# Six adaptive-modulation parts: weighted sums on GpSimd, partition sums on TensorE

## The edit

Six of the eight parts of the attentions (x = 0, 1, 2, 6, 7, 8) are computed in another way. GpSimd multiplies each chunk of 128 x 1024 weights by its column of silu(c), in place in the ring, and adds it to the single buffer `ada_sum`, waiting for each instruction before the next. TensorE waits for the sum and adds up its partitions with four matmuls by ones. Part 0 is taken up behind job 6 of the diff projections, part 1 behind job 10, part 2 at step 2 of the attention (parts 3 and 4 stay matmuls, at steps 4 and 7); in NSA, parts 6, 7 and 8 are taken up at steps 3, 7 and 11 in place of 1, 5 and 9. The slots of these parts are counted by GpSimd in a semaphore of their own, `pool_used`; the order of the loads in the ring is unchanged.

```diff
-ADA_STEP = {"diff": (0, 1, 2, 3, 7), "nsa": (1, 5, 9)}
-ADA_X = {"diff": 0, "nsa": 6}
+ADA_DIFF, ADA_NSA = 5, 3
+ADA_AFTER = {6: 0, 10: 1}
+ADA_STEP = {"diff": (2, 4, 7), "nsa": (3, 7, 11)}
+POOL_X = (0, 1, 2, 6, 7, 8)
+ADA_X = {"diff": 2, "nsa": 6}
...
+        def await_free(sp, n):
+
+            if n in pool_slots:
+                sp.wait_ge(S("pool_used"), pool_slots.index(n) + 1)
+            else:
+                sp.wait_ge(S("slot_used"), used(n))
...
+        ada_sum = extra[:, 0:1024]
...
                 if n >= RING:
-                    sp.wait_ge(S("slot_used"), n - RING + 1)
+                    await_free(sp, n - RING)
...
                     last.then_inc(S(finished(j)[0]), 1)
+                    if j in ADA_AFTER:
+                        ada_pooled(ADA_AFTER[j], 6)
...
+            def ada_pooled(x, bank):
+
+                pe.wait_ge(S("pool_used"), 4 * POOL_X.index(x) + 4)
+                for j in range(4):
+                    last = mmul(ps[32 * j:32 * j + 32, bank, 0:T], K("ones")[:, 0:32], ada_sum[:, T * j:T * j + T],
+                                start=True, stop=True)
+                last.then_inc(S("ada_mm"), 1)
+
             def ada_other(x):
-                ada_part(ADA_FIRST + x, ps[:, o_bank(o_user["ada", x]), 0:T])
+                bank = o_bank(o_user["ada", x])
+                if x in POOL_X:
+                    ada_pooled(x, bank)
+                else:
+                    ada_part(ADA_FIRST + x, ps[:, bank, 0:T])
...
         def _(pool):
-            nc.gpsimd.memset(rowsA[:, :, :], 0.0).then_inc(S("rows_zero"), 1)
+            nc.gpsimd.memset(rowsA[:, :, :], 0.0).then_inc(S("pool_chain"), 1)
+            done = [1]
+
+            def link(ins):
+                ins.then_inc(S("pool_chain"), 1)
+                done[0] += 1
+                pool.wait_ge(S("pool_chain"), done[0])
+
+            pool.wait_ge(S("cpad_ready"), 1)
+            for i, x in enumerate(POOL_X):
+                if i:
+                    pool.wait_ge(S("ada_mm"), i)
+                for k in range(C):
+                    n = ada_slot(ADA_FIRST + x, k // 2)
+                    if k % 2 == 0:
+                        pool.wait_ge(S(f"slot{n % RING}"), 16 * (n // RING + 1))
+                    w = ada_view(n)[:, k % 2, :]
+                    link(nc.gpsimd.tensor_scalar(w if k else ada_sum, w, cpad[:, k, 0:1], None, ALU.mult))
+                    if k:
+                        last = nc.gpsimd.tensor_tensor(ada_sum, ada_sum, w, ALU.add)
+                        if k % 2:
+                            last.then_inc(S("pool_used"), 1)
+                            pool.wait_ge(S("pool_used"), 4 * i + k // 2 + 1)
+                        else:
+                            link(last)
```

More of the change, by code:

```diff
@@ L310, in ada_slot, with pool_reserve, used @@
             return ada_slots[p] + j
+        pool_slots = []
+        def pool_reserve():
+            pool_slots.extend(range(n_slot[0], n_slot[0] + 4))
+            ada_reserve()
+        def used(n):
+            return n + 1 - sum(s < n for s in pool_slots)
+        def await_free(sp, n):
[3 more added lines that the diff above has]
+                sp.wait_ge(S("slot_used"), used(n))
         def ada_view(n):
@@ L373, in out_jobs @@
                         s, need=need, eng="dve") for s in range(4)]
-        for _ in ADA_STEP["diff"]:
-            ada_reserve()
+        for x in range(ADA_DIFF):
+            (pool_reserve if x in POOL_X else ada_reserve)()
         ph["diff_out"] = len(jobs)
@@ L446, in program @@
         nsa_w2 = len(jobs) - 2
-        for _ in ADA_STEP["nsa"]:
-            ada_reserve()
+        for x in range(6, 6 + ADA_NSA):
+            (pool_reserve if x in POOL_X else ada_reserve)()
         ph["nsa_out"] = len(jobs)
@@ L586, in finished @@
         def finished(j):
-            return ("slot_used", jobs[j]["slot"] + 1) if jobs[j]["last"] else ("job_part", part_no[j] + 1)
+            return ("slot_used", used(jobs[j]["slot"])) if jobs[j]["last"] else ("job_part", part_no[j] + 1)
         def evacuated(j):
@@ L965, in load_experts2 @@
                 expert_slots(1, range(0, 2))
-                sp.wait_ge(S("slot_used"), e2_slot[l, 0, 24] + 1)
+                sp.wait_ge(S("slot_used"), used(e2_slot[l, 0, 24]))
                 sp.dma_start(hT[:, 0:2, :], A["p_2"][l, 0].rearrange("(a p) n -> p a n", p=P)).then_inc(S("p_in"), 16)
@@ L1301, in attention @@
                 else:
+                    if name == "diff":
+                        pe.wait_ge(S("ada_evac"), 1 + len(ADA_AFTER))
                     await_need(pe, ("job", ph[{"diff": "diff_out", "mla": "even_out", "gqa": "odd_out"}[name]] - 1))
@@ L1836, in ada_row @@
             def ada_row(x, bank):
-                act.wait_ge(S("slot_used"), ada_slot(ADA_FIRST + x, 3) + 1)
+                if x in POOL_X:
+                    act.wait_ge(S("ada_mm"), POOL_X.index(x) + 1)
+                else:
+                    act.wait_ge(S("slot_used"), used(ada_slot(ADA_FIRST + x, 3)))
                 func(ada_rows[x], ps[:, bank, 0:T], ACT.Copy).then_inc(S("ada_evac"), 1)
@@ L1844, in evacuate @@
                         jobs[j]["evac"](jobs[j]["bank"]).then_inc(S("proj_evac"), 1)
+                    if j in ADA_AFTER:
+                        ada_row(ADA_AFTER[j], 6)
             def squares(n):
@@ L2044, in experts1 @@
                 for g in range(E1_GROUPS):
-                    act.wait_ge(S("slot_used"), n0 + 12 * g + 4)
+                    act.wait_ge(S("slot_used"), used(n0 + 12 * g + 3))
                     func(sg[:, 0:ff], ps[:, 0, 0:ff], ACT.Silu).then_inc(S("e1_sg"), 1)
@@ L2055, in experts1 @@
                         blocks(g + 1)
-                    act.wait_ge(S("slot_used"), n0 + 12 * g + 12)
+                    act.wait_ge(S("slot_used"), used(n0 + 12 * g + 11))
                     for h in range(2):
@@ L2082, in experts2 @@
                         evacuate(span[f"gate{l}"][:2])
-                    act.wait_ge(S("slot_used"), e2_slot[l, i, 31] + 1)
+                    act.wait_ge(S("slot_used"), used(e2_slot[l, i, 31]))
                     func(sg[:, :], psf(0, 2), ACT.Silu).then_inc(S("sg_ready"), 1)
@@ L2092, in experts2 @@
                             func(tail_rows[which], psf(4, 2), ACT.Copy).then_inc(S("tail_rows"), 1)
-                    act.wait_ge(S("slot_used"), e2_slot[l, i, 47] + 1)
+                    act.wait_ge(S("slot_used"), used(e2_slot[l, i, 47]))
                     for h in range(2):
@@ L2123, in _ @@
             act.dma_start(cst[:, 0:N_FIRST], A["consts"][:, 0:N_FIRST]).then_inc(S("consts"), 16)
-            act.wait_ge(S("rows_zero"), 1)
+            act.wait_ge(S("pool_chain"), 1)
             param(rowsA[0:96, 0, :], A["ada_b"].rearrange("l (r c) -> (l r) c", c=P))
@@ L2641, in experts1 @@
                     dve.wait_ge(S("e1_sg"), g0 + g + 1)
-                    dve.wait_ge(S("slot_used"), n0 + 12 * g + 8)
+                    dve.wait_ge(S("slot_used"), used(n0 + 12 * g + 7))
                     if (m, g) in LATE_ROUTER:
```

## The computation

```python
c_act = jax.nn.silu(c)                       # (1, 1024)
for i in range(DEPTH):                       # DEPTH = 2
    mod = c_act @ ada_w[i] + ada_b[i]        # (1, 1024) @ (1024, 6144)
    sh1, sc1, g1, sh2, sc2, g2 = jnp.split(mod[:, None, :], 6, axis=-1)
    h = _rmsnorm(x, norm_g[i, 0]) * (1.0 + sc1) + sh1
    mix = diff_attention(h, ...) if i == 0 else nsa_attention(h, ...)
    x = x + g1 * mix
    h = _rmsnorm(x, norm_g[i, 1]) * (1.0 + sc2) + sh2
    x = x + g2 * hier_moe(h, ...)
```

## The kernel as it stood

| what | before |
|---|---|
| time, median of 3 runs | 2131.33 us (2130.61 to 2134.07) |
| the profiled execution: its time, its span | 2130.7 us, 2128.6 us |
| TensorE (PE) busy | 1711.6 us, 80% of the span |
| VectorE (DVE), ScalarE (ACT) busy | 437.6 us, 407.7 us |
| GpSimd (POOL) busy | 0.6 us |
| chain that ended last | PE 52%, DMA 36%, DVE 5% |
| moved by DMA | 716.14 MB, mean 336 GB/s |
| part matmuls (L1188) | 768 of 12 parts, 379 ns median each, overlapping |

### Its profile

The page is one execution under the profiler, slowest core; times in us unless marked ns, Lnnn a source line. Parts: engine busy times, 40 slices in busy tenths (PEclk is TensorE's granted clock), DMA queues, the critical chain, the costliest instruction groups (busy, mean ns, idle before and its releaser), DMA issues.

```text
span 2128.6 us, 31381 instructions
## 1 busy us (share of the span) xinstructions
PE 1711.6 (80%) x13201; PEld 1058.3 (50%) x13201; DVE 437.6 (21%) x1085; ACT 407.7 (19%) x961; POOL 0.6 (0%) x5
## 2 busy tenths in 40 slices
PE   6999997899999877999996575556899975765656
PEld 5868664567576544586762131211577541322213
DVE  3343210124633101135300010000253200100002
ACT  3041311123523111224121010000233210000001
POOL 0000000000000000000000000000000000000000
PEclk9999999999999999999998787887999998777878
DMA  9878799987636999934699999999926799999996
GB/s 358 273 271 333 291 415 418 370 246 259 215 139 279 391 405 417 318 127 139 227 409 419 421 421 421 421 422 421 364 90 259 281 418 421 421 421 421 421 422 272
DMA packets 186899, 716.14 MB, mean 336 GB/s; under 512 B 28636, under 2 KB 96136, under 8 KB 117896
## 3 DMA queue, kind: packets, MB, share of 16 engines
q1 hardware_dynamic: 186044, 713.61, 85.4%
q10 hardware_dynamic: 716, 0.53, 0.1%
HBM read 826.30 MB, written 1.05 MB: 389 GB/s over the span
## 4 chain that ended last, share of the span: by engine, by line
PE 52%; DMA 36%; DVE 5%; SPq 3%; ACT 2%; issue 2%; ACTq 0%; DVEq 0%
DMA ring<-in_w 27%; PE ps L1043 20%; PE ps L1518 7%; PE ps L1421 6%; DMA ring<-in_moe_w_up 6%; PE ps L1569 2%; PE ps L1020 2%; PE ps L1449 2%; PE ps L1431 2%; PE ps L1188 1%; PE ps L1404 1%; SPq L849 1%; DMA ring<-in_ada_w 1%; DMA ring<-in_moe_w_gate 1%; SPq L915 1%
## 5 line engine op out<-in xcount | busy, mean ns | idle before, releaser
L1518 PE MATMUL ps<-ring,ptb 128*32 128x512 f32 x1904 | 305.6, 796 | 192.7 <-DMA ring<-in_w 180.3
L1518 PEld LDWEIGHTS ps<-ring,ptb 128*32 128x32 f32 x1904 | 79.8, 140 | 404.8 <-issue 390.5
L1421 PE MATMUL ps<-ring,hT 128*32 128x256 f32 x3072 | 192.0, 408 | 50.8 <-DMA ring<-in_moe_w_up 29.2
L1569 PE MATMUL ps<-ring,pb 128*32 128x512 f32 x1024 | 149.2, 733 | 72.5 <-DMA ring<-in_w 71.2
L1421 PEld LDWEIGHTS ps<-ring,hT 128*32 128x32 f32 x3072 | 115.4, 117 | 133.7 <-issue 84.0
L1043 PE MATMUL ps<-xT,ring 128*128 128x256 f32 (+2 forms) x640 | 140.0, 388 | 1.4 <-ACT xT L1871 0.6
L1043 PEld LDWEIGHTS ps<-xT,ring 128*128 128x128 f32 (+2 forms) x640 | 115.0, 187 | 27.2 <-issue 9.0
L1569 PEld LDWEIGHTS ps<-ring,pb 128*32 128x32 f32 x1024 | 40.1, 130 | 173.0 <-issue 168.6
L1043 PE MATMUL ps<-hT,ring 128*128 128x256 f32 x544 | 121.1, 385 | 1.5 <-ACT hT L1871 1.5
L2705 DVE TENSOR_TENSOR kT<-pb,ps 128x1024 f32<-128x1024 f32 x8 | 9.8, 1221 | 512.0 <-ACT pb L2084 512.0
L1043 PEld LDWEIGHTS ps<-hT,ring 128*128 128x128 f32 x544 | 104.7, 194 | 17.0 <-issue 1.9
(11 more groups left out here) (507 smaller groups left out, 1878.0 us busy)
## 6 DMA issues: line engine op xcount, KB each, us to landing
ring<-in_w SPq DMA_DIRECT2D x358, 1024.0 KB
ring<-in_moe_w_gate SPq DMA_DIRECT2D x96, 1024.0 KB
ring<-in_moe_w_up SPq DMA_DIRECT2D x96, 1024.0 KB
ring<-in_moe_w_down SPq DMA_DIRECT2D x96, 1024.0 KB
ring<-in_ada_w SPq DMA_DIRECT2D x48, 1024.0 KB
ring<-in_diff_w_in SPq DMA_DIRECT2D x12, 1024.0 KB
ring<-in_w_o SPq DMA_DIRECT2D x8, 1024.0 KB
ring<-in_ple_gate_w SPq DMA_DIRECT2D x8, 1024.0 KB
```

The costliest lines, as they stand in the source:

```text
L1421: last = mmul(ps[32 * j:32 * j + 32, a, 0:ff], xblk[g % 2][:, k, 32 * j:32 * j + 32], w[j][:, ff * k:ff * k + ff], start=(k == 0), stop=(k ...
L1518: last = mmul(ps[32 * j:32 * j + 32, 2 * a + h, :], xg[:, k, 32 * j:32 * j + 32], w[j][2 * k2 + h], start=(k == 0), stop=(k == C - 1))
L1569: last = mmul(ps[32 * j:32 * j + 32, 6 + h, :], hidT2[:, c, 32 * j:32 * j + 32], w[j][2 * c2 + h], start=(c == 0), stop=(c == C - 1))
```

## Timing with the edit

The edit cost 5.8% of the run time.

The changed kernel takes 2252.92 us (median of 4 runs, 2248.49 to 2255.38) against 2130.97 us for the kernel before: ratio 1.0582, 95% interval 1.0556 to 1.0607, or 122 us more. The prediction was 2189 us, 58 us more: the direction was right, the size less than half of what came.

What follows compares the result with a forecast made beforehand. TensorE was taken to set the pace, waiting in order for GpSimd's serial chains: +30 us in the diff attention, +26 us in NSA, perhaps 2 us of slower clock, +58 us with savings counted in: 2189 us, range 2150 to 2226.

Steps and rivals of the forecast that it cites:

- TensorE waits in order and gets nothing back later: Both attention stages: TensorE waits in order for each sum; the 12-slot ring stops later loads running ahead, so nothing returns.
- Where the waits fall: Diff and NSA attentions: 28 us at part 0, part 1 just ready, part 2 +30 us, NSA parts 7 and 8 +26 us.
- The long wait at part 0: Diff projections: TensorE wants the sum after job 6, at 84.6 us; GpSimd ends near 112, 28 us of waiting.
- the two NSA waits made by the one sum buffer: NSA attention: part 7 begins only when TensorE has taken 6, and 8 after 7; +26 us.
- part 6 ready in time: NSA attention: GpSimd's sum for part 6 is there when TensorE wants it, so no wait.
- just ready: Diff projections: part 1 is wanted after 30 us more of jobs and its sum is ready then, at 143 us.
- the forecast counted from 546 us and compared with 581: NSA attention: TensorE takes part 6 near 546; part 8 ends at 546 + 61 = 607 us against 581 before, +26 us.
- The chain of some 30 us a part: GpSimd, each pooled part: eight multiplies at 1.5 us, seven adds at twice 1.1 plus a little, waits between; some 30 us.
- it had said 173: Diff attention: part 2 comes at 173 us, against 143.6 for its end before, +30 us.
- The 19 us saved on TensorE: Six pooled parts: four short matmuls, about 0.5 us, replace 3.66 us each; some 19 us saved, all on the path.
- The 2 us allowed for the slower clock: TensorE after the waits: a slower clock adds perhaps 2 us.

## Looking back

### Why the prediction was right in direction and too small by half

The main cause of the 122 us is that TensorE waits, in order, for a serial chain on GpSimd: 101.1 us of waiting at five of the six sums (38.5, 9.4, 11.7, 20.7 and 21.0 us). With the parts merely moved to the new places, and all sums on TensorE, the kernel took 2134 us. With waits added to that, behind chains of single-column multiplies of 41 to 48 us that left VectorE's speed as it was, it took 2278: 138.3 us of waiting cost 144. With the kernel before and nearly the same passes on GpSimd beside it, nobody waiting, it took 2162.

- **That TensorE waits in order and gets nothing back later: right.** The delay was 66.4 us behind the diff attention and 125.9 behind the NSA attention, and 117.8 of it was left at the end of the span. The 8 us between are no more than executions of the kernel before differ by (2117 to 2136 us).
- **Where the waits fall: right but for one.** The long wait at part 0, the two NSA waits made by the one sum buffer, and part 6 ready in time came as described. Part 1, called "just ready", made TensorE wait 9.4 us, since the chain was longer than the 30 us of jobs beside it. In the NSA attention the forecast counted from 546 us and compared with 581, where the kernel before takes up part 6 (step 1) and ends part 8 (step 9); the changed kernel takes them up at steps 3 and 11. Both figures are about 6 us too early (551.7 and 587.2 by the trace before), and that they cancel is luck.
- **The chain of some 30 us a part: the step that failed.** It was estimated as eight multiplies of 1.5 us, seven adds of a little over 2.2 us, and the wait after each. The add was near (2.34 us). The multiply took 2.84 us, nearly twice the estimate: 8 x 1.34 = 10.7 us a part, and the chain lasted 40.4 us. On top came about 1.3 us between the end of a chain and the start of the next, which had been left out, and a start at 84.5 us and not 82. With these numbers the prediction's own sum closes: 84.5 + 3 x 40.4 + 2 x 1.3 = 208.3 us for the end of part 2's chain, measured 209.2; it had said 173. So 36 of the 64 us that were missing lie here. In the NSA attention the last sum comes 83 us after part 6, where it had said 61: another 22. The kernel with chains half as long, 36 us slower than before with one wait of 18.7 us, agrees with this.
- **What GpSimd does to VectorE: not in the sum.** A four-column multiply of VectorE rose from 0.17 to 1.1 us on average while GpSimd ran, and nearly the same passes with nobody waiting cost 30 us. In the changed kernel most of that hides: TensorE took 20 us from one NSA sum to the next in place of 12, but then still waited for GpSimd, whose chain takes 40. It shows ahead of part 6, which TensorE reached 5.7 us later than the delay until then and the new place explain, though GpSimd had ended its sum 13.5 us before. With the passes beside the kernel before and nobody waiting, part 6 came 5.7 us late in the NSA attention too (89.3 us behind the start of its projections, against 83.6). The Trainium skill says in "SBUF — State Buffer", section "SBUF: two separate sides", that VectorE and GpSimd share a port pair under an exclusive lock: of a GpSimd instruction and a VectorE instruction in a two-port mode, or with two inputs in SBUF while GpSimd reads there, the one that starts first has the pair for its whole instruction, and "the other fully blocks". The trace agrees as far as it goes: the longest four-column multiply took 2.35 us, near the length of a GpSimd pass, and a reduction from PSUM was not slowed (0.42 us in both). In which mode the multiply ran no run shows.
- **The 19 us saved on TensorE: not seen in the time.** The parts' own matmuls took 15.0 us less (43.9 before; 22.9 and 6.0 after), but TensorE's busy time in the two attention stages stayed as it was (126.0 to 125.6 us and 127.0 to 128.4). A sum's take-up took 1.08 us where TensorE had waited and 0.64 us where it had not, and the matmuls behind each wait ran slower for some steps: the granted clock was 0.50 of full speed, 1.2 GHz, in the 2 us behind the wait for part 7, and 0.80 as a mean of either stage, against 0.97 and 0.96 before. The 2 us allowed for the slower clock were too few for TensorE's work: in the kernel with the waits alone, five parts of 3.66 us took 12.8 us more in all. How much of this reaches the time of the changed kernel was not measured; beside a chain, slower matmuls only shorten the wait that follows.

In the Trainium skill, "GPSIMD Engine Reference", section "Elementwise — side-by-side cycle accounting", a two-input add of 2048 f32 columns takes 4497 ns. Half of that, 2.25 us, is an estimate for 1024; the trace's mean for the add is 2.36 us, so the two nearly agree.

### What to carry to other kernels

Before work moves to an idle engine, write out its chain pass by pass at that engine's own rates, with the hand-over at both ends, and compare it with the work that the waiting engine has in between: here 40 us of GpSimd replaced 3.7 us of TensorE, with 30 us of projections or 12 us of NSA attention to hide it in. A pass with one input need not be cheaper than one with two (2.84 us against 2.34), and the time of a write alone (0.95 us for a memset of 128x1024) says little about it. And look at what an engine that is "free" does to the others once it works: here VectorE's four-column multiply went from 0.17 to 1.1 us.

### What the runs showed of the hardware that had not been expected

- On GpSimd a multiply of 128x1024 f32 by a column took 2.84 us, more than an add of two such operands (2.34 us; 1.91 us where both operands are one buffer). A constant in place of the column made no difference (2.85 us). Why the multiply is the slower one stays open.
- A multiply of a single column took 0.285 us, and about 0.09 us passed to the next one that waited for its semaphore: 0.376 us a step.
- With the same matmuls, the waits raised the busy time of the parts' matmuls by 11.1 us: 47.0 us without them, 58.1 us with them. The granted clock was 0.53 to 0.59 in the five parts behind a wait and 1.00 in the one that had not waited. The busy lines of the two pages and the group of these matmuls in each, first the new places alone, then the waits without the traffic:

```profile
PE 1713.1 (80%) x13201; PEld 1056.6 (50%) x13201; DVE 437.4 (20%) x1085; ACT 408.1 (19%) x961; POOL 0.6 (0%) x5
...
L1211 PE MATMUL ps<-ring,extra 128*32 128x256 f32 x768 | 47.0, 395 | 7.9 <-DMA ring<-in_ada_w 5.8
```

```profile
PE 1724.3 (76%) x13201; PEld 1062.5 (47%) x13201; DVE 437.5 (19%) x1085; ACT 407.8 (18%) x961; POOL 199.2 (9%) x648
...
L1211 PE MATMUL ps<-ring,extra 128*32 128x256 f32 x768 | 58.1, 471 | 140.4 <-issue 83.6
```

VectorE's busy time is the same in both (437.4 and 437.5 us), against 478.7 us in the changed kernel. TensorE's whole busy time is no measure of the waits: it was 1724.0 us also in the run where GpSimd worked and nobody waited.
